# An expert weight ring of 16 slots instead of 12, with paired steps and LN2's rows broadcast by TensorE

**Trace summary.** The page is one execution under the profiler, slowest core; times in us unless marked ns, Lnnn a source line. Parts: engine busy times, 40 slices in busy tenths (PEclk is TensorE's granted clock), DMA queues, the critical chain, the costliest instruction groups (busy, mean ns, idle before and its releaser), DMA issues.

```text
span 1636.6 us, 16944 instructions
## 1 busy us (share of the span) xinstructions
PE 1381.3 (84%) x6692; PEld 610.1 (37%) x6693; DVE 549.5 (34%) x928; ACT 127.1 (8%) x200; POOL 74.3 (5%) x22
## 2 busy tenths in 40 slices
PE   4888999998899967698777688887999777999873
PEld 2334444344444434343133143233453232454421
DVE  2104479962375255113221121231113221202315
ACT  0001200202300000001000000000001000000000
POOL 1000000440000006000000000000000000000000
PEclk9899999999999978799897889997999886999976
DMA  9996878653999399999999999999977999996993
GB/s 370 390 398 218 302 291 292 239 206 113 407 389 401 126 371 405 403 414 423 424 423 423 424 423 424 424 423 424 423 308 302 423 424 423 424 410 207 419 423 129
DMA packets 107267, 584.56 MB, mean 357 GB/s; under 512 B 13875, under 2 KB 16139, under 8 KB 47964
## 3 DMA queue, kind: packets, MB, share of 16 engines
q1 hardware_dynamic: 96640, 562.07, 85.5%
q10 hardware_dynamic: 10588, 21.98, 3.6%
HBM read 580.80 MB, written 3.21 MB: 357 GB/s over the span
## 4 chain that ended last, share of the span: by engine, by line
PE 55%; DMA 33%; DVE 4%; issue 3%; SPq 1%; POOL 1%; ACT 1%; ACTq 0%; DVEq 0%; POOLq 0%
PE bank L716 21%; DMA late<-in_w_e_down_dram 16%; PE bank L1032 12%; DMA ring<-in_w_e_gate_dram 8%; PE bank L1045 7%; PE bank L966 3%; DMA late<-in_w_e_up_dram 3%; PE bank L1009 3%; DMA ring<-in_w_e_up_dram 3%; DMA ring<-in_w_in_dram 2%; PE bank L655 1%; PE bank L1072 1%; SPq L300 1%; DMA ring<-in_w_mod_dram 1%; PE bank L1106 1%
## 5 line engine op out<-in xcount | busy, mean ns | idle before, releaser
L1032 PE MATMUL bank<-ring,work 128*32 128x512 f32 (+2 forms) x1536 | 316.1, 686 | 95.2 <-DMA ring<-in_w_e_up_dram 37.5
L716 PE MATMUL bank<-ring,hT 128*128 128x512 f32 x768 | 339.4, 602 | 9.8 <-ACT arena L473 3.3
L716 PEld LDWEIGHTS bank<-ring,hT 128*128 128x128 f32 x768 | 146.7, 193 | 200.7 <-issue 192.8
L1032 PEld LDWEIGHTS bank<-ring,work 128*32 128x32 f32 (+2 forms) x1536 | 84.5, 131 | 306.1 <-issue 164.4
L1009 PE MATMUL bank<-work,arena 128*128 128x128 f32 x1088 | 143.7, 296 | 7.2 <-DVE work L1474 7.2
L1009 PEld LDWEIGHTS bank<-work,arena 128*128 128x128 f32 x1088 | 139.0, 211 | 26.4 <-issue 18.2
L1229 DVE SCALAR_TENSOR_TENSOR arena<-work,late,arena 128x256 f32<-128x256 f32 x240 | 95.9, 478 | 0.0
L1045 PE MATMUL bank<-ring,work 128*32 128x512 f32 (+2 forms) x512 | 89.1, 595 | 0.0
L1194 DVE SCALAR_TENSOR_TENSOR work<-ring,late,work 128x2048 f32<-128x2048 f32 x30 | 70.0, 2380 | 28.4 <-DMA ring<-in_w_mod_dram 28.4
L1486 DVE COPY work<-bank 128x512 f32<-128x512 f32 x68 | 47.0, 691 | 86.0 <-PE bank L1009 86.0
L1521 DVE COPY work<-bank 128x512 f32<-128x512 f32 x11 | 7.6, 690 | 196.9 <-PE bank L1032 196.9
(11 more groups left out here) (252 smaller groups left out, 872.3 us busy)
## 6 DMA issues: line engine op xcount, KB each, us to landing
ring<-in_w_mod_dram SPq DMA_DIRECT2D x96, 1024.0 KB, 9.1
ring<-in_w_e_gate_dram SPq DMA_DIRECT2D x96, 1024.0 KB, 22.1
ring<-in_w_e_up_dram SPq DMA_DIRECT2D x96, 1024.0 KB, 23.6
ring<-in_w_e_down_dram SPq DMA_DIRECT2D x64, 1024.0 KB, 25.9
ring<-in_w_in_dram SPq DMA_DIRECT2D x40, 1024.0 KB, 5.1
hT<-in_w_e_down_dram SPq DMA_DIRECT2D x32, 1024.0 KB, 26.6
late<-in_w_e_down_dram SPq DMA_DIRECT2D x32, 1024.0 KB, 27.2
ring<-in_w_out_dram SPq DMA_DIRECT2D x16, 1024.0 KB, 11.7
```

The costliest lines, as they stand in the source:

```text
L716: last = mm(ps[bank[k]][:, :], hT[:, kt, g * P:(g + 1) * P], ring[:, n % SLOTS, i * 1024 + hf * BANK:i * 1024 + (hf + 1) * BANK], start=(k ...
L1032: last = mm(ps[bank][at:at + rows, :], XT[:, kt, 0:rows], buffer(i % DEEP)[:, k * 1024 + hf * BANK:k * 1024 + (hf + 1) * BANK], start=(i < ...
```

**Starting point.**

| | before |
|---|---|
| median of 3 runs | 1634.44 us |
| profiled execution, its own time | 1638.37 us |
| span of that execution | 1636.6 us |
| TensorE busy | 1381.3 us (84%) |
| VectorE busy | 549.5 us (34%) |
| moved by DMA | 584.56 MB, mean 357 GB/s |
| mean granted TensorE clock | 0.912 of full speed |

**Reference program.**

```python
h  = x * (1 + sc2) + sh2
probs = softmax(h @ w_router + b_router)      # best group of 4, then top 2 in it
f  = sum over the token's 2 experts e of  gate * ((silu(h @ w_g[e]) * (h @ w_u[e])) @ w_d[e])
x  = layernorm(ALPHA * x + g2 * f) * ln2_g + ln2_b
# w_g, w_u: (16, 2048, 1024); w_d: (16, 1024, 2048)
```

**Patch.** The ring for experts gets 16 slots: the 4 new ones lie in `work`, where `XT`, `hs`, `hh`, `lng` and `lnb` lay. `hs`, `ups` (for `hh`), `gate32`, `hTs`, `hT8` and `yf` now share one place of 2048 columns in `arena`, and `places` and `sel` lie over constants that are no longer needed. As 24 units are not a multiple of 16, the loop over steps runs in pairs, with the three bodies written out twice. In `gain_add` the product with g2 stays in PSUM, and the bank is released by the add. The full broadcast of g2 is issued after the LN1 work on GpSimd. LN2's gain and bias come in as 32 rows of 128, and TensorE broadcasts them into the eight PSUM banks after the last step.

```diff
-DEEP = 12
+DEEP = 16
+NPAIR = (NSTEP + 1) // 2
...
             if sl < SLOTS:
                 return ring[:, sl, :]
-            if sl < SLOTS + 2:
-                return hT[:, KT // 2 * (sl - SLOTS):KT // 2 * (sl - SLOTS + 1), :].rearrange("p k t -> p (k t)")
-            return late[:, UNIT * (sl - SLOTS - 2):UNIT * (sl - SLOTS - 1)]
+            if sl < SLOTS + 4:
+                return work[:, UNIT * (sl - SLOTS):UNIT * (sl - SLOTS + 1)]
+            if sl < SLOTS + 6:
+                half = sl - SLOTS - 4
+                return hT[:, KT // 2 * half:KT // 2 * (half + 1), :].rearrange("p k t -> p (k t)")
+            return late[:, UNIT * (sl - SLOTS - 6):UNIT * (sl - SLOTS - 5)]
...
+        def count(t, per, plus):
+
+            j, odd = t
+            return j * (2 * per) + (odd * per + plus)
+
...
-            with nc.Fori(0, NSTEP, 1, engines=bass.OrderedEngineSet([eng.engine]), head_slot={eng.engine: 0}) as t:
-                go = eng.value_load(steps[0:1, 3, bass.ds(t, 1)], min_val=0, max_val=1)
+            with nc.Fori(0, NPAIR, 1, engines=bass.OrderedEngineSet([eng.engine]), head_slot={eng.engine: 0}) as j:
+                for odd in range(2):
+                    t = (j, odd)
+                    go = eng.value_load(steps[0:1, 3, bass.ds(count(t, 1, 0), 1)], min_val=0, max_val=1)
...
-                    if first and i < SLOTS:
-                        sp.wait_ge(used, PE_UNITS + i - SLOTS + 1)
-                    elif first and i == SLOTS:
-                        sp.wait_ge(lg_ps, 2)
-                    elif first and i == SLOTS + 2:
+                    if w < SLOTS:
+                        sp.wait_ge(used, PE_UNITS + w - SLOTS + 1)
+                    elif w == SLOTS:
+                        sp.wait_ge(h2_rdy, 2)
+                    elif w == SLOTS + 4:
+                        sp.wait_ge(lgT_ps, 2)
+                    elif w == SLOTS + 6:
                         sp.wait_ge(g2_row, 32)
-                    elif not first or i >= DEEP:
-                        sp.wait_ge(used, t * STEP_UNITS + (PE_UNITS + i - DEEP + 1))
-                    sp.dma_start(dst, src).then_inc(slot[sl], 16)
+                    elif w >= DEEP:
+                        sp.wait_ge(used, PE_UNITS + w - DEEP + 1)
+                    sp.dma_start(buffer(w % DEEP), src).then_inc(slot[w % DEEP], 16)
...
             act.wait_ge(g2_row, 32)
-            broadcast(g2b, 3, g2_in)
...
+            act.wait_ge(places_rdy, 1)
+            act.dma_start(ln2_rows[0:KT, :], r128(ln2_g[0])).then_inc(s_ln2, 16)
+            act.dma_start(ln2_rows[KT:2 * KT, :], r128(ln2_b[0])).then_inc(s_ln2, 16)
             act.wait_ge(x1_rdy, 2)
-            act.dma_start(lng, ln2_g[0].partition_broadcast(P)).then_inc(s_ln2, 16)
-            act.dma_start(lnb, ln2_b[0].partition_broadcast(P)).then_inc(s_ln2, 16)
+            broadcast(g2b, 3, g2_in)
...
             for_steps(pe, one, two, four)
+
+            pe.wait_ge(added, 1)
+            pe.wait_ge(s_ln2, 32)
+            for b in (0, 4, 1, 5, 2, 6, 3, 7):
+                for i in range(4):
+                    r = KT * (b // 4) + 4 * (b % 4) + i
+                    last = mm(ps[b][:, i * P:(i + 1) * P], ident[0:2 * KT, r:r + 1].broadcast_to([2 * KT, P]), ln2_rows,
+                              start=True, stop=True)
+                last.then_inc(ln2_ps, 1)
...
-                        v.tensor_tensor(gained[j % 4], ps[j][:, :], g2b[:, g, q * BANK:(q + 1) * BANK],
-                                        ALU.mult).then_inc(st_add, 1)
+                        v.tensor_tensor(ps[j][:, :], ps[j][:, :], g2b[:, g, q * BANK:(q + 1) * BANK],
+                                        ALU.mult).then_inc(st_gain, 1)
...
-                        v.tensor_tensor(xres[:, g, cs], gained[(j - 1) % 4], xres[:, g, cs], ALU.add)
+                        v.tensor_tensor(xres[:, g, cs], ps[j - 1][:, :], xres[:, g, cs], ALU.add).then_inc(st_add, 1)
...
-                for hf in range(2):
-                    cs = slice(hf * D // 2, (hf + 1) * D // 2)
-                    link(v.scalar_tensor_tensor(xres[:, g, cs], xres[:, g, cs], small[:, 36 + 2 * g:37 + 2 * g], lng[:, cs],
+                for q in range(NQ):
+                    cs = slice(q * BANK, (q + 1) * BANK)
+                    dve.wait_ge(ln2_ps, 2 * q + 1)
+                    link(v.scalar_tensor_tensor(xres[:, g, cs], xres[:, g, cs], small[:, 36 + 2 * g:37 + 2 * g], ps[q][:, :],
                                                 ALU.subtract, ALU.mult))
-                    v.scalar_tensor_tensor(xres[:, g, cs], xres[:, g, cs], small[:, 42 + g:43 + g], lnb[:, cs],
+                    dve.wait_ge(ln2_ps, 2 * q + 2)
+                    v.scalar_tensor_tensor(xres[:, g, cs], xres[:, g, cs], small[:, 42 + g:43 + g], ps[4 + q][:, :],
                                            ALU.mult, ALU.add).then_inc(t_out[g], 1)
```

More of the change, by code:

```diff
@@ L113, in hybrid_step @@
         quarters = sb("quarters", [P, NE])
-        steps = sb("steps", [P, 5, NSTEP + 1], I32)
+        steps = sb("steps", [P, 5, NSTEP + 2], I32)
         def part(t, at, *dims):
@@ L151, in hybrid_step @@
         g1b = part(arena, 4096, G, D)
-        yf = part(arena, 8192, D)
         kTt = part(work, 0, 2, HEADS, P)
@@ L170, in hybrid_step @@
         B2b = part(work, 4096, G, D)
[L172 to L176, removed]
+        XT = part(work, 8192, KT, CAP)
+        lng = part(arena, 4096, D)
+        lnb = part(arena, 6144, D)
+        mix = arena[:, 8192:10240]
+        hs = mix[:, 0:1024].rearrange("p (a b) -> p a b", a=2)
+        ups = mix[:, 512:1024]
+        gate32 = mix[:, 1024:1280]
+        hTs = mix[:, 1280:1536].rearrange("p (c s) -> p c s", c=4)
+        hT8 = mix[:, 1024:2048].rearrange("p (c s) -> p c s", c=FT)
+        yf = mix
         junk = part(work, 8192, BANK)
@@ L179, in hybrid_step @@
         wr_pairs = late[:, UNIT + 1792 - NE:UNIT + 1792 + KT * NE]
-        hT8 = part(work, 8192, FT, P)
-        hTs = part(work, 8192, 4, 2 * ONE)
-        places = part(work, 9216, 4 * P)
+        wsel = part(work, 10240, G, CAP)
         fold = part(work, 10496, TWO)
-        sel = part(work, 9728, G, CAP)
-        wsel = part(work, 9984, G, CAP)
-        wselT = part(work, 10240, G, P)
+        wselT = sb("wselT", [P, G, P])
         ident = const[:, C_ID:C_ID + P]
@@ L190, in hybrid_step @@
         rest = [const[:, C_RESTF:C_RESTF + P], const[:, C_RESTB:C_RESTB + P]]
+        places = const[:, C_INCF:C_INCF + 4 * P]
+        sel = const[:, C_BEFORE:C_BEFORE + G * P].rearrange("p (g s) -> p g s", g=G)
+        ln2_rows = const[0:2 * KT, C_IOTA:C_IOTA + P]
         before = const[:, C_BEFORE:C_BEFORE + P]
@@ L265, in seg_slice @@
             return slice(32 * q, 32 * q + 32)
+        def count(t, per, plus):
+            j, odd = t
+            return j * (2 * per) + (odd * per + plus)
         def for_steps(eng, one, two, four):
             eng.wait_ge(tab_rdy, 1)
-            with nc.Fori(0, NSTEP, 1, engines=bass.OrderedEngineSet([eng.engine]), head_slot={eng.engine: 0}) as t:
-                go = eng.value_load(steps[0:1, 3, bass.ds(t, 1)], min_val=0, max_val=1)
[L273 to L281, removed]
+            with nc.Fori(0, NPAIR, 1, engines=bass.OrderedEngineSet([eng.engine]), head_slot={eng.engine: 0}) as j:
+                for odd in range(2):
+                    t = (j, odd)
+                    go = eng.value_load(steps[0:1, 3, bass.ds(count(t, 1, 0), 1)], min_val=0, max_val=1)
+                    with eng.If(go > 0):
+                        size = eng.value_load(steps[0:1, 1, bass.ds(count(t, 1, 0), 1)], min_val=1, max_val=3)
+                        with eng.If(size < 2):
+                            one(t)
+                        with eng.If(size == 2):
+                            two(t)
+                        with eng.If(size > 2):
+                            four(t)
+                        eng.wait_ge(tab_rdy, 2)
         block = ctx.enter_context(nc.Block())
@@ L334, in _, with expert @@
             segment(5, range(SEG5_DVE, KT))
-            def expert(t, e, first=False):
+            def expert(t, e):
                 for i in range(STEP_UNITS):
-                    sl = i % DEEP
+                    w = t * STEP_UNITS + i
                     r = i // 2
                     if i < 16:
-                        w = w_e_gate if i % 2 == 0 else w_e_up
-                        src = w[0, e, r * 256:(r + 1) * 256, :].rearrange("(p i) n -> p (i n)", i=2)
-                        dst = buffer(sl)
+                        stack = w_e_gate if i % 2 == 0 else w_e_up
+                        src = stack[0, e, r * 256:(r + 1) * 256, :].rearrange("(p i) n -> p (i n)", i=2)
@@ L361, in _ @@
             sp.wait_ge(tab_rdy, 2)
-            with sp.Fori(0, MAX_EXTRA) as j:
-                go = sp.value_load(steps[0:1, 3, bass.ds(j + NE, 1)], min_val=0, max_val=1)
-                eo = sp.value_load(steps[0:1, 0, bass.ds(j + NE, 1)], min_val=0, max_val=NE - 1)
```

(94 more changed lines are left out.)

88 lines of the change are left out of this document (43 added, 45 removed).

**Forecast.** From the router's end on, expert weights set the time, with DMA engines mostly full at 424 GB/s. Sum: 1634.4 - 19.8 (ring) - 4.9 (LN2 transfers) + 1.0 (LN2 on VectorE) + 1.0 (late release, loop) = 1611.7 us; predicted 1612, range 1603 to 1624 us.

**Effect.** The kernel now needs 5.7% more time.

| | before | after |
|---|---|---|
| median | 1634.34 us (4 runs, 1630.79 to 1639.62) | 1728.17 us (4 runs, 1725.21 to 1729.39) |
| ratio, 95% interval | | 1.0569 [1.0545, 1.0593] |
| profiled execution, its own time / span | 1638.37 / 1636.6 us | 1728.62 / 1726.8 us |
| TensorE busy | 1381.3 us (84%) | 1349.0 us (78%) |
| moved by DMA, mean | 584.56 MB, 357 GB/s | 584.35 MB, 338 GB/s |

The stretches of the kernel after that answer to the earlier trace rows have the same columns. TensorE comes to its two steps of 128 rows later than before, so the windows are cut to where these steps now lie.

What follows compares the result with a forecast made beforehand.

Steps and rivals of the forecast that it cites:

- The doubled loop body costs something at branches, but mostly while TensorE waits for weights: Expert loop written out in pairs: branch costs mostly hidden behind weight waits; 1.0 us together with the late PSUM release.
- The way to a slower kernel: Expert loop: paired bodies stall engines at branches, 1.2 us in each of 16 steps, deeper ring useless; about 1651 us, chance 0.03.
- A ring of 16 saves 9.9 us at each of two stalls, 19.8 us in all.: Two 128-row expert steps: four more units land before the DMA stops, 9.9 us each, both savings reaching the end.
- LN2 by TensorE saves 4.9 us of transfers and costs 1.0 us.: LN2 rows shrink from 1 MB to 16 KB, saving 4.9 us; smaller VectorE pieces and chaining cost 1.0 us, matmuls hidden.
- PSUM is released later, about 1 us: Steps two and four: the add now releases the bank, so clearing comes later, about 1 us where TensorE limits.
- the moved g2 broadcast is off the path: g2 broadcast issued later: no cost, since the first step needing all of it comes much later.
- the last unit of the last expert is waited for 28.19 us: End of the expert stage: the final 1 MB weight unit is waited for 28.19 us.

**Why the prediction was wrong.**

The main cause: written out twice, TensorE's loop no longer stays in the engine, and its code is fetched anew in every round, 15 packets of 16 KB for two steps. The fetches come one after another, 5 to 8 us apart for the most part, so TensorE stands 11 to 28 us before nearly every step, 234.2 us in all, and 18.9 us more before LN2's broadcast. With the change as it is, but TensorE's 16 steps in a row without a loop, the kernel took 1614.43 us instead of 1728.17 us: 113.7 us come from this alone. The kernel before with nothing but the pairs took 1758.17 us.

Full transfers make a fetch longer, but they are not what makes TensorE wait. Before LN2's broadcast seven packets came while the DMA engines moved 6 GB/s, and TensorE still waited 18.9 us, 13.1 us more than for the last adds alone; the wait with seven packets at 397 GB/s was 28.0 us.

Point by point:

- *"The doubled loop body costs something at branches, but mostly while TensorE waits for weights"* (1.0 us in the sum with the late release). This is the step that failed. Its first half mistook the kind of cost: in a loop that is held, branches cost nothing that could be measured (1641.35 us with the loop, 1641.85 us without, ring of 12), while each wait for code, of several fetches in series, takes 11.1 to 28.0 us. Its second half is true only in part: of 253 us of waits, some 114 us reached the end. In the steps of 32 rows, where the transfers set the time, free slots hide much of a wait, since the transfers go on (418 GB/s between 900 and 1000 us, with waits in it). Around steps of 64 and 128 rows TensorE itself is near the limit or over it, and the wait is paid. Against the kernel with the steps in a row, the matmuls on the last unit start 101.0 us later (1678.1 against 1577.1 us) and the end from the statistics on is 13.1 us longer (37.0 against 23.9 us). The waits also lower TensorE's granted clock (0.80 against 0.90 between 900 and 1000 us); what that costs within the 113.7 us was not separated.
- *The way to a slower kernel* (stalls at branches in each step, 1.2 us each, 1651 us) looked in the right place, at the pairs, but not at the fetches that cost the time, and its 1.2 us a step compare with about 15 us measured (234.2 us in 16 steps). Its other half, a deeper ring that gives nothing, was wrong. The trace before had a row that pointed there: the one wait of 15.0 us with no releaser, before the second step, in which four packets of code come and after which none does. At 15 us for each of 16 steps it would have given far more, and a chance above 0.03.
- *A ring of 16 saves 9.9 us at each of two stalls, 19.8 us in all.* Right in mechanism. Idle transfer time at the two steps fell from 42.5 to 20.8 us, 21.7 us less, when both kernels ran without a loop on TensorE. The whole kernel gained 27.4 us (1641.85 to 1614.43). 3.8 us of the rest are transfers that went on between 600 and 700 us (398 against 414 GB/s); for about 2 us, or 4 us between the two executions that were traced, no row was found.
- *LN2 by TensorE saves 4.9 us of transfers and costs 1.0 us.* Wrong in sign. With the old ring and the old loop, but all else of the change, the kernel took 1641.35 us, 7.3 us more than before. 4.2 us of it lie behind the last add. The broadcast's 32 matmuls, 64 in the trace since each is done in two parts in float32, take 14.0 us and do not hide behind 5.9 us of statistics: VectorE waits 2.8 us for their banks, in three pieces. The other 1.4 us are VectorE's own, where 1.0 us was forecast: an operation of LN2 that reads PSUM takes 746 ns and not 682 ns. TensorE's granted clock is 0.50 at the end, the lower of its two levels (1.2 GHz), after it has waited idle. Waiting for code is not needed for that: it is also 0.50 from 1612 to 1640 us with a ring of 12 and the steps in a row, where TensorE had stood 5.2 us for the last adds. Of the same 7.3 us, 3.1 us lie in the stage before, where moreover 4.9 us were to be saved. The bytes were saved as forecast (queue q10 moved 19.90 MB instead of 21.98). But between 600 and 700 us the transfers ran at 389 instead of 403 GB/s, 3.3 us, and the full rate after it was 421 to 423 GB/s in kernels with slots of the ring in the working buffer and 424 GB/s in those without, by an estimate 4 us over 850 us. What causes either was not tried.
- *PSUM is released later, about 1 us*, and *the moved g2 broadcast is off the path*: no run tested them alone; together with LN2 they are within the 7.3 us.

The prediction also has it that the last unit of the last expert is waited for 28.19 us. That is the time from the issue of the transfer to its landing, and no term of the sum uses it; in the kernel before TensorE stood idle 1.35 us for that unit:

```profile
1604.59 1.93 PE L1045 MATMUL bank<-late,work 128*32 128x512 f32 x8 [1.35 <-DMA late<-in_w_e_down_dram]
```

So the sum without the fetches would have been 1612 us, and that kernel measured 1614.43 us, by a ring that gave 7.6 us more than forecast and other parts that gave about 10 us less (7.3 us lost where 2.9 us were to be gained). That the two nearly meet is luck.

**What to carry to other kernels.**

Before a loop is unrolled, count the instructions of its body on each engine, blocks of 256 for TensorE, and count also the blocks that a round only touches at its branches: here 131 instructions behind a condition that never holds cost 202 us. The sign in the trace is an instruction queue whose packets grow with the rounds, together with waits on "issue" (waits that no transfer and no engine ends) at the head of a body. Count the fetches that come in series, too: here most of them added 5 to 8 us each, with the DMA engines full or nearly idle. A deeper ring is worth its slots only if it can be had without longer code on the engine that sets the pace.

**What the runs showed of the hardware.**

- By the count of blocks made after the runs, a loop on TensorE fell from no fetch to a fetch of all it touches in one step: 8 blocks of 16 KB with 0 packets a round, 9 blocks with 9, 10 blocks with 10. The kernel before, with 1,771 instructions and 8 blocks, stood just at the edge.
- Length alone did not matter: a loop of 2,371 instructions with three conditions ran at 1631.46 us, one of 1,902 with four at 1837.57 us.
- A wait for code is several fetches in series. In the changed kernel seven packets took 28.0 us of TensorE's time beside transfers at 397 GB/s and 18.9 us beside 6 GB/s. From one fetch or pair to the next it was mostly 5.7 to 7.7 us in the first and 4.7 to 5.4 us in the second, though a packet itself took 0.9 to 2.2 us.
- Code in a row is fetched ahead at no visible cost: 53 packets, and waits of 1.9 us in all before the steps, the longest 0.6 us, while the DMA engines ran at 422 GB/s.
